# Value products of two attention heads issued as one pair on the column halves of TensorE

**Trace summary.** The page is one execution under the profiler, slowest core; times in us unless marked ns, Lnnn a source line. Parts: engine busy times, 40 slices in busy tenths (PEclk is TensorE's granted clock), DMA queues, the critical chain, the costliest instruction groups (busy, mean ns, idle before and its releaser), DMA issues.

```text
span 1210.5 us, 18766 instructions
## 1 busy us (share of the span) xinstructions
PE 1124.4 (93%) x7880; PEld 868.2 (72%) x7880; DVE 523.8 (43%) x996; ACT 428.6 (35%) x764; POOL 40.7 (3%) x46
## 2 busy tenths in 40 slices
PE   7999999999999999999999979977789999898775
PEld 6999999988578999999987735433369776343331
DVE  5665545795653666554764401100047433010001
ACT  5443344553553443343465401000044543010001
POOL 0000000030010000000400000000004000000000
PEclk9999999999989999999999989988889999899888
DMA  9844452461304554555285599999996829999996
GB/s 362 315 175 173 175 175 105 175 234 71 139 1 150 204 198 180 179 199 181 105 347 209 214 417 420 420 420 421 422 387 246 360 107 400 419 422 420 422 420 277
DMA packets 45913, 322.71 MB, mean 267 GB/s; under 512 B 5384, under 2 KB 5640, under 8 KB 7808
## 3 DMA queue, kind: packets, MB, share of 16 engines
q1 hardware_dynamic: 44304, 314.71, 65.8%
q0 software_dynamic: 688, 3.69, 0.9%
q10 hardware_dynamic: 832, 3.05, 0.7%
HBM read 320.36 MB, written 3.16 MB: 267 GB/s over the span
## 4 chain that ended last, share of the span: by engine, by line
PE 74%; DMA 16%; DVE 5%; ACT 2%; issue 2%; SPq 1%; ACTq 0%; DVEq 0%
PE bank L1250 13%; PE bank L1252 13%; PE bank L1251 13%; DMA arena<-in_stream 7%; PE bank L1813 6%; DMA ring<-in_stream 4%; PE bank L1260 4%; PE bank L1792 3%; PE bank L1827 3%; PE bank L1676 2%; DMA G<-in_stream 2%; DMA sq<-in_stream 2%; PE bank L1304 2%; PE bank L1338 2%; PE bank L1314 2%
## 5 line engine op out<-in xcount | busy, mean ns | idle before, releaser
L1250 PE MATMUL bank<-r_hi,w_hi 128*128 128x272 f32 (+1 forms) x928 | 266.0, 287 | 0.0
L1252 PE MATMUL bank<-r_hi,w_lo 128*128 128x272 f32 (+1 forms) x928 | 265.5, 286 | 0.0
L1251 PE MATMUL bank<-r_lo,w_hi 128*128 128x272 f32 (+1 forms) x928 | 265.2, 286 | 0.0
L1955 DVE TENSOR_TENSOR w_lo<-ring,w_hi 128x2048 fp32r<-128x2048 f32 x65 | 148.9, 2292 | 130.3 <-ACT w_hi L855 130.3
L855 ACT ACTIVATE w_hi<-ring 128x2048 fp32r<-128x2048 f32 x65 | 124.5, 1917 | 207.5 <-PE bank L1252 207.5
L1250 PEld LDWEIGHTS bank<-r_hi,w_hi 128*128 128x128 f32 x928 | 176.1, 190 | 0.2
L1252 PEld LDWEIGHTS bank<-r_hi,w_lo 128*128 128x128 f32 x928 | 176.1, 190 | 0.0
L1251 PEld LDWEIGHTS bank<-r_lo,w_hi 128*128 128x128 f32 x928 | 175.6, 189 | 0.1
L2459 DVE TENSOR_TENSOR arena<-arena,bank 128x256 f32<-128x256 f32 x16 | 6.7, 421 | 238.5 <-ACT arena L1145 238.5
L1145 ACT ACTIVATE arena<-bank 128x256 f32<-128x256 f32 x16 | 6.1, 383 | 257.8 <-PE bank L1813 257.8
L1813 PE MATMUL bank<-arena 128*32 128x512 f32 x360 | 56.8, 705 | 29.4 <-DMA arena<-in_stream 17.3
(11 more groups left out here) (376 smaller groups left out, 1957.8 us busy)
## 6 DMA issues: line engine op xcount, KB each, us to landing
ring<-in_stream SPq DMA_DIRECT2D x153, 1024.0 KB, 5.1
arena<-in_stream SPq DMA_DIRECT2D x71, 1024.0 KB, 22.0
sm<-in_stream SPq DMA_DIRECT2D x17, 1024.0 KB, 25.4
G<-in_stream SPq DMA_DIRECT2D x10, 1024.0 KB, 21.8
w_ukv<-in_stream SPq DMA_DIRECT2D x10, 1024.0 KB, 23.5
xn<-in_stream SPq DMA_DIRECT2D x10, 1024.0 KB, 24.6
sq<-in_stream SPq DMA_DIRECT2D x10, 1024.0 KB, 25.5
mixT<-in_stream SPq DMA_DIRECT2D x8, 1024.0 KB, 24.2
```

The lines of the kernel that those rows point to most:

```text
L1250: mm(dst, w_high, x_high, start=first, stop=False)
L1251: mm(dst, w_high, x_low, start=False, stop=False)
L1252: return mm(dst, w_low, x_high, start=False, stop=last)
L1955: V.tensor_tensor(w_lo[:, q % 2, :], chunk((A_FFN1, A_FFN2)[f] + q), w_hi[:, q % 2, :].bitcast(F32), ALU.subtract).then_inc(S("w_lo_ready" ...
```

**Timings so far.**

| | us |
|---|---|
| median of 3 executions | 1211.4 (1210.37 to 1213.55) |
| span of the profiled execution | 1210.5 |
| TensorE busy in it | 1124.4 (93%) |
| VectorE busy | 523.8 (43%) |
| ScalarE busy | 428.6 (35%) |
| mean granted TensorE clock, as a share of full speed | 0.966 |

**Task.**

```python
def mla_mixer(...):                  # 8 heads, keys of 64+32, values of 64
    for i in range(S // Q_BLOCK):    # 2 blocks of 128 queries; keys up to the block's end
        s = jnp.einsum('bqhd,bkhd->bhqk', q[:, q0:q1], k[:, :q1]).astype(jnp.float32) * scale
        s = jnp.where(allowed, s, -1e30)
        p = jax.nn.softmax(s, axis=-1).astype(v.dtype)
        outs.append(jnp.einsum('bhqk,bkhd->bqhd', p, v[:, :q1]))

def stick_breaking_mixer(q, k, v):   # 4 heads of 64
    z = jnp.einsum('bqhd,bkhd->bhqk', q[:, q0:q1], k[:, :q1]).astype(jnp.float32) * scale
    log_1m_beta = jnp.where(strict, -jax.nn.softplus(z), 0.0)
    between = lax.cumsum(log_1m_beta, axis=3, reverse=True) - log_1m_beta
    a = jnp.where(strict, jnp.exp(jax.nn.log_sigmoid(z) + between), 0.0).astype(v.dtype)
    outs.append(jnp.einsum('bhqk,bkhd->bqhd', a, v[:, :q1]))

def hybrid_layer(x, ...):
    ya, yb, yc = mla_mixer(...), stick_breaking_mixer(...), pool_mixer(...)
    x = x + jnp.einsum('bsm,md->bsd', jnp.concatenate([ya, yb, yc], axis=-1), w_out)
    return x + hier_moe(rms_norm(x, norm2_g), ...)
```

**Patch.** The loop issues the value products of units g and g+1 together in every second step, from step 4 on, key tile by key tile and alternating between the two heads, so that neighbouring products write different halves of the output rows. The outputs are copied one step later, and the turning of a unit waits for the copy of the turned probabilities two units back, where it waited for the output's copy. In stick-breaking the products of heads 0 and 1, and of 2 and 3, are interleaved: for the scores by halves of the contracted rows, for the value products by halves of the output rows, with one wait for both heads.

```diff
--- before.py
+++ after.py
@@ -1102,7 +1102,7 @@
                             nc.scalar.activation(mixT[:, 6 + t, 0:T2], bank[3][:, T2 * t:T2 * t + T2], ACT.Copy,
                                                  scale=gain(G_PS + 2 * l + t)).then_inc(S("pool_saved"), 1)
 
-                steps(SEG_M[l], (save_T, 2), (save_o, 3), (exps, 0), (save_pool, 0))
+                steps(SEG_M[l], (save_T, 2), (save_o, 4), (exps, 0), (save_pool, 0))
                 link(copy(rs[:, 0, :], sums[:, 0, :], ACT.Sqrt))
                 for d in range(KT):
                     act.wait_ge(S("residual_ready"), 8 * (3 + 2 * l) + d + 1)
@@ -1319,7 +1319,7 @@
                 u = units_all[g]
                 pe.wait_ge(S("probs_ready"), g + 1)
                 if g >= 2:
-                    pe.wait_ge(S("o_saved" if u["kind"] == "m" else "aT_saved"), g - 1)
+                    pe.wait_ge(S("aT_saved"), g - 1)
                 nq = u["nq"]
                 for k, nk in key_tiles(u):
                     ins = nc.tensor.transpose(turn_bank(u, g)[0:nk, nq * k:nq * k + nq],
@@ -1591,11 +1591,12 @@
                 for u in range(GAINED, 7):
                     layer_unit(u, l, P * (u % 2))
                 unit_free(pe, l, 5)
-                for h in range(SH):
-                    b, t = 64 * (h % 2), h // 2
-                    mm(bank[4 + h][:, 0:T2], kbT[b:b + 64, t, 0:P], qbT[b:b + 64, t, :], start=True, stop=True)
-                    mm(bank[4 + h][:, T2:384], kbT[b:b + 64, t, P:T2], qbT[b:b + 64, t, P:T2],
-                       start=True, stop=True).then_inc(S("z_ready"), 1)
+                for t in range(2):
+                    for b in (0, 64):
+                        mm(bank[4 + 2 * t + b // 64][:, 0:T2], kbT[b:b + 64, t, 0:P], qbT[b:b + 64, t, :], start=True, stop=True)
+                    for b in (0, 64):
+                        mm(bank[4 + 2 * t + b // 64][:, T2:384], kbT[b:b + 64, t, P:T2], qbT[b:b + 64, t, P:T2],
+                           start=True, stop=True).then_inc(S("z_ready"), 1)
                 for u in (7, 8, 9):
                     layer_unit(u, l, P * (u % 2))
                 pe.wait_ge(S("square_saved"), len(SQUARED1) + 3 * (l + 1))
@@ -1643,12 +1644,15 @@
                     bank_free(base + 17 + t, base)
                     mm(bank[(17 + t) % 4][:, :], ckv[:, 0, P * t:P * t + P], w_ukv[:, 512:1024],
                        start=True, stop=True).then_inc(S("proj_ready"), 1)
-                for h in range(SH):
-                    b = 64 * (h % 2)
-                    pe.wait_ge(S("stick_ready"), SH * l + h + 1)
-                    mm(bank[4 + h][b:b + 64, 0:T2], vb[:, 0, 64 * h:64 * h + 64], ln[:, h, 0:T2], start=True, stop=True)
-                    mm(bank[4 + h][b:b + 64, P:T2], vb[:, 1, 64 * h:64 * h + 64], ln[:, h, T2:384], start=False, stop=True,
-                       skip_group_check=True).then_inc(S("stick_o_ready"), 1)
+                for pair in ((0, 1), (2, 3)):
+                    pe.wait_ge(S("stick_ready"), SH * l + pair[1] + 1)
+                    for h in pair:
+                        b = 64 * (h % 2)
+                        mm(bank[4 + h][b:b + 64, 0:T2], vb[:, 0, 64 * h:64 * h + 64], ln[:, h, 0:T2], start=True, stop=True)
+                    for h in pair:
+                        b = 64 * (h % 2)
+                        mm(bank[4 + h][b:b + 64, P:T2], vb[:, 1, 64 * h:64 * h + 64], ln[:, h, T2:384], start=False, stop=True,
+                           skip_group_check=True).then_inc(S("stick_o_ready"), 1)
                 unit_free(pe, l, 14)
                 unit_free(pe, l, 16)
                 unit_free(pe, l, 17)
@@ -1662,6 +1666,21 @@
                         for t in range(2):
                             ins = mm(bank[3][:, T2 * t:T2 * t + T2], w_pool[:, t, :], pd[:, t, :], start=True, stop=True)
                         ins.then_inc(S("pool_y_ready"), 1)
+
+                def value_pair(g):
+                    pe.wait_ge(S("aT_saved"), g + 2)
+                    if g >= 2:
+                        pe.wait_ge(S("o_saved"), g)
+                    pair = units_all[g:g + 2]
+                    kts = key_tiles(pair[0])
+                    for k, nk in kts:
+                        for i, u in enumerate(pair):
+                            b = u["base"]
+                            ins = mm(bank[6 + (g + i) % 2][b:b + 64, 256:256 + u["nq"]], u["v"][0](k, nk),
+                                     u["aT"][0:nk, (g + i) % 2, u["nq"] * k:u["nq"] * k + u["nq"]],
+                                     start=(k == 0), stop=(k == len(kts) - 1))
+                            if k == len(kts) - 1:
+                                ins.then_inc(S("o_ready"), 1)
 
                 def mixed(k):
                     return mixT[:, (k + 4) % KT, 0:T2]
@@ -1694,8 +1713,8 @@
                     if count == 2:
                         beside(n + 1)
                     n += count
-                    if j >= 3:
-                        pv(g - 3)
+                    if j >= 4 and j % 2 == 0:
+                        value_pair(g - 4)
                 down(A_OUT2[l], 2, 4, mixed, lambda k: [("o_saved", SEG_M[l][1] - 7 + 2 * (k - 4) + 1)])
                 last = l == LAYERS - 1
                 x_bank = 0 if last else 4
```

**Outcome.** Change in run time: -0.79%.

| | before | after |
|---|---|---|
| median, us | 1210.88 (1209.61 to 1213.55, 4 executions) | 1202.58 (1199.14 to 1204.05, 4 executions) |
| ratio after to before | | 0.9921, 95% interval 0.9904 to 0.9937 |
| profiled execution: its time, its span | span 1210.5 | 1202.97, span 1201.2 |
| TensorE busy in it | 1124.4 | 1115.8 |
| mean granted TensorE clock | 0.966 | 0.963 |

The change made the kernel 0.8% faster. A loop's length is read from the start of its first scores (line 1314) to the start of the rest of the output projection (line 1260). The timeline of TensorE after, first layer, answers to the earlier trace rows and to the stick-breaking row; line 1679 holds the paired value products, line 1651 stick-breaking's.

What follows compares the result with a forecast made beforehand. TensorE was taken to bound the attention loop; 1.1 us from visits and 2.7 us from overlap give 3.8 us a layer, 7.6 us for two, less about 1 us: 1204.8 us, range 1201.0 to 1210.0.

Steps and rivals of the forecast that it cites:

- The sum behind the forecast: Attention loops: 3.8 us saved a layer, 7.6 us for two layers, with about 1 us taken off.
- TensorE bounds the loop: Layers' attention loop: TensorE is busy for all 33.40 us, ScalarE for 19.10 and VectorE for 14.93.
- The passes of two heads overlap, 2.7 us a layer: Loop's paired value products: half the passes vanish, 4 times 0.22 us in the first query block, 4 times 0.46 in the second.
- The price of a pass: Loop's value visits: two passes more cost 0.23 us, so a pass of 128 columns takes 0.11 us.
- The sign that the forecast went by: Experts: four weight loads of 32 columns pass in 0.13 us and the next four come 0.30 us later.
- Eight visits less save 1.1 us a layer: Attention loop: 8 visits of 16 remain in each layer, each removed visit saving about 0.14 us beyond its passes.
- About 1 us is lost because ScalarE's chain shows in the shorter steps: Loop: pairs issue one step later, ScalarE's copy of transposed weights waits for them, and shorter steps expose it; about 1 us.
- The slower outcome: Loop: copy, output and exponentials queue behind each pair; TensorE waits about 1 us per pair, 8 us a layer; slower 0.06.
- Stick-breaking gives nothing: Stick-breaking: no gain, since its four 256-column passes already show 0.66 us together, fewer than one after the other would take.
- What the loop saves reaches the end: Experts behind the loop stream at a DMA share of 1.00; an earlier loop end starts that stream earlier and should reach the end.

**Why the prediction was right, and where a term was off.**

The forecast was 1204.8 us with a range of 1201.0 to 1210.0; the change measured 1202.58 us against 1210.88 us, a ratio of 0.9921 (0.9904 to 0.9937). The main cause of the gain is the attention loop of the two layers, which fell from 33.28 us to 28.90 us in each, 8.8 us together. Of the 4.4 us in a layer, 2.54 us are the overlap of two heads on the column halves, and 1.84 us come from half as many visits (a visit is one interruption of the other products by value products), net of the waits that the change brings. With the pairs kept and both heads put on the same half, the loop took 31.44 us; with the later schedule and no pairs it took 33.51 us.

The sum behind the forecast was 6.6 us, and the loops gave 8.8 us: the visits were worth more than forecast, the overlap a little less and the waits cost more, so that the misses partly cancel. The time came out 2.2 us below the middle of a range 9 us wide.

- **TensorE bounds the loop: right.** It was busy for all of the loop before and for 28.25 of 28.90 us after, so what is taken from it shortens the loop almost one to one.
- **The passes of two heads overlap, 2.7 us a layer: right.** The two kernels that differ only in the half that the odd head writes differ by 2.54 us in the loop. The price of a pass was 0.11 us as forecast. The sign that the forecast went by was the overlap of 32-column weight loads in the experts; that products of 64 columns overlap too was a guess from it, and it held.
- **Eight visits less save 1.1 us a layer: too small.** The forecast counted 0.14 us a visit, what lay between the end of its passes and the next start. Two steps of the first block with one visit less and two passes less are 0.55 us shorter (3.52 to 2.97 us), so a visit costs about 0.33 us beyond its passes. The missing part stands in the neighbours' rows: a product that follows a visit needs about 0.10 us more to the next start (0.33 us for two passes of 128 columns, where 0.22 us do elsewhere), and the visit itself begins about 0.1 us late. Eight times 0.33 us are 2.6 us. Less the 0.87 us that the two waits at the end of the loop cost, this gives 1.8 us, and 1.84 us were measured.
- **About 1 us is lost because ScalarE's chain shows in the shorter steps: right in kind, too small in size.** The forecast meant both layers together. TensorE idles 0.65 us in each loop, nearly all of it in two waits near the end, where the steps have one product of the output projection beside them or none; from start to next start these two cost 0.87 us a loop, 1.7 us together. One is for probabilities that VectorE scales. The other, ahead of the last pair, is ScalarE's chain: its copy of turned probabilities waited for the pair before (the row below), and the last pair then waited 0.43 us for ScalarE's copy of an output. The slower outcome, a wait of about 1 us in every pair, did not come: ahead of these two waits TensorE does not idle in the loop at all.

```profile
658.63 0.39 ACT L923 ACTIVATE arena<-bank 128x256 f32<-128x256 f32 x1 [0.42 <-PE bank L1679]
```

- **Stick-breaking gives nothing: right.** Its value products take 1.53 us in pairs and 1.52 us in the old order, since neighbouring heads overlapped already. The 0.66 us that the forecast read for four passes of 256 columns runs to a modelled end; to the next operation they take 0.48 us before (632.59 to 633.07), hardly more than the 0.43 us of two such passes in the loop. The scores gain 0.1 us a layer.
- **What the loop saves reaches the end: right.** In all versions together the time follows the loops: 8.8 us saved in the loops go with 8.3 us of the median time; with pairs whose two heads write one half, 3.7 us saved go with 4.1 us (1211.81 to 1207.7); with no pairs each loop is 0.2 us longer and the time is within the interval of no change (0.9996, 0.9982 to 1.0009). The DMA engines, about half idle in the loop (0.49 before, 0.56 after), get their buffers earlier and then run at a share of 1.01 behind it; a late product that waited for their weights began 12.2 us earlier in the profiled execution after (1190.64 and 1178.43), as much as the second loop ended earlier.

The Trainium skill, "TensorEngine Tiling (Array Packing)", Key Properties, states that tiles work independently of one another and that a change of the tiling mode drains the engine. The trace agrees with the first by the 2.54 us of overlap, and with the second as far as it shows a loss of about 0.33 us for a value product of 64 columns between products of 128 columns; that this loss is a drain, no run here shows by itself.

**What to carry to other kernels.**

Where TensorE bounds a stage and products that use half of the array's columns stand one at a time among full ones, group them so that neighbours write different halves: here the second was free, and each visit that vanished was worth some 0.3 us. Neighbourhood matters, the order inside the group did not, so heads whose value products already follow each other need no interleaving. Price such a visit over whole steps, not from its own row, since part of its cost stands in the rows of the products beside it.

**What the runs showed of the hardware.**

```profile
660.86 0.41 PEld L1338 LDWEIGHTS bank<-arena 128*64 128x64 f32 x4 [0.17 <-issue]
660.86 0.65 PE L1338 MATMUL bank<-arena 128*64 128x128 f32 x4
...
661.44 0.30 PEld L1314 LDWEIGHTS bank<-arena 128*128 128x128 f32 x2 [0.17 <-issue]
661.44 0.70 PE L1314 MATMUL bank<-arena 128*128 128x256 f32 x2
...
661.77 0.41 PEld L1676 LDWEIGHTS bank<-mixT,ring 128*128 128x128 f32 x2
...
661.98 0.59 PE L1676 MATMUL bank<-mixT,ring 128*128 128x256 f32 x2
```

Between two products of 128 output rows the load starts ahead of its product, here by 0.21 us (661.77 and 661.98). At the start of a visit and at the product behind it the load starts with its product (660.86 and 661.44). This stands beside the cost of a visit in the neighbours' rows; what holds the load back, no run here shows.

**The same instructions ran at two speeds.** The output projection of the first block, which no version changes, took 16.05 us before and 14.01 us after, read along the chain of work that ended last. The windows over it, before and then after, show the clock:

```profile
354.89:370.94 16.05, 16.05 (x67) 13.77 (x67) 0.52 (x2) 0.78 (x3) 0.00 (x0) 0.87 0.19 65
```

```profile
354.81:368.82 14.01, 14.01 (x66) 12.31 (x67) 0.52 (x2) 0.78 (x3) 0.00 (x0) 1.00 0.22 75
```

The granted clock was 0.87 in the one and 1.00 in the other. In the kernel without pairs it took 15.99 us, and 14.01 us in the other three: pairs whose heads write one half, pairs head by head, and the change in the loop alone. So this difference of 2 us belongs to an execution and not to the change; it is most of the 2.2 us by which the profiled execution after is ahead at the first loop. The 1.2 us that it gains between the two loops come in the same way: near the end of the first layer's experts the same eight passes took 3.75 us before (from 884.03 us on) and 1.97 us after (from 878.18 us on), with a mean granted clock of 0.66 in the ten us from 880.0 us on before and of 0.82 in the ten from 873.4 us on after.

**At the end the clock took back some of the lead.** The last stretch of TensorE after:

```profile
1183.41 1.94 PE L1846 MATMUL bank<-w_ukv,arena 128*32 128x512 f32 x8
1186.15 3.75 PE L1854 MATMUL bank<-G,sq 128*128 128x512 f32 x4 [0.81 <-ACT G L1154]
1189.84 1.58 PE L1846 MATMUL bank<-xn,arena 128*32 128x512 f32 x8
```

and the same instructions before:

```profile
1195.61 1.06 PE L1827 MATMUL bank<-w_ukv,arena 128*32 128x512 f32 x8 [0.39 <-DMA w_ukv<-in_stream]
1197.49 1.95 PE L1835 MATMUL bank<-G,sq 128*128 128x512 f32 x4 [0.81 <-ACT G L1154]
1199.37 1.06 PE L1827 MATMUL bank<-xn,arena 128*32 128x512 f32 x8
```

Before, TensorE waited for the weights (0.39 us idle for a transfer); after, it ran these products at about half the speed, 3.75 us against 1.95 us, and came in behind the weights. In the 18 us that end 10 us ahead of the span's end the mean granted clock was 0.74 before and 0.60 after, 0.61 with pairs whose heads write one half, 0.61 without pairs, 0.81 with pairs head by head and 0.72 with the change in the loop alone. Kernels with the whole gain in the loop show 0.60, 0.81 and 0.72, those without it 0.74, 0.61 and 0.61, so nothing here ties it to the change; but it hides 2.9 us when the two single profiles are compared.
